# Dense attentions: vector and scalar work pair by pair, later stores, and bias products ahead of the score products

### What is the reference?

```python
s_loc = einsum('bhqd,bhkcd->bhqkc', q_r, k_band) * scale + bias        # neighbourhood attention
s_ctx = einsum('bhqd,bhld->bhql', q_r, k_ctx) * scale
p = softmax(concatenate([s_loc, s_ctx], axis=-1), axis=-1)
out = einsum('bhqkc,bhkcd->bhqd', p_loc, v_band) + einsum('bhql,bhld->bhqd', p_ctx, v_ctx)
...
s = einsum('bhqd,bhkd->bhqk', q_blk, k) * scale                        # dense (latent) attention
out = einsum('bhqk,bhkd->bhqd', softmax(s, axis=-1), v)
```

### Which lines change?

In the two dense attentions, three orders change. TensorE makes the bias products of a pair first, opening the accumulation, and adds the scores to them (the "A" attention keeps the scores first). ScalarE takes both exponentials of the next pair, then both copies of this pair, and stores a pair's result two steps later instead of one. VectorE takes maxima and scaling of one pair before it goes to the next, where it used to take the maxima of the next pair before the second scaling of this one.

```diff
@@ TensorE, scores(p)
+                    def biases(start):
+                        for u in us:
+                            bank, bias = score_bank(u0 + u, L), units[u]["bias"]
+                            if bias is not None:
+                                mm = pe.matmul(bank[:, 0:bias.shape[-1]], IDENT, bias, start=start, stop=not start,
+                                               skip_group_check=start)
+                                if not start:
+                                    mm.then_inc(scores_ready, 1)
+                    bias_first = L != "A"
+                    if bias_first:
+                        biases(True)
                     for u in us:
                         bank, x = score_bank(u0 + u, L), units[u]
-                        mm = pe.matmul(bank[:, 0:x["nk"]], x["q"], x["k"], start=True, stop=x["bias"] is None)
-                        if x["bias"] is None:
+                        alone = x["bias"] is None
+                        mm = pe.matmul(bank[:, 0:x["nk"]], x["q"], x["k"], start=alone or not bias_first,
+                                       stop=alone or bias_first, skip_group_check=bias_first and not alone)
+                        if alone or bias_first:
                             mm.then_inc(scores_ready, 1)
-                    for u in us:
-                        bank, bias = score_bank(u0 + u, L), units[u]["bias"]
-                        if bias is not None:
-                            pe.matmul(bank[:, 0:bias.shape[-1]], IDENT, bias, start=False, stop=True
-                                      ).then_inc(scores_ready, 1)
+                    if not bias_first:
+                        biases(False)
@@ ScalarE, attention
                 for p in range(n_pairs):
-                    for u in (2 * p, 2 * p + 1):
-                        if p + 1 < n_pairs:
-                            expo(u + 2)
-                        copy_turned(u)
+                    if p + 1 < n_pairs:
+                        expo(2 * p + 2)
+                        expo(2 * p + 3)
+                    copy_turned(2 * p)
+                    copy_turned(2 * p + 1)
                     if merge_next and p == n_pairs - 2:
                         split(f"{L}gate000", first_chunk(L))
-                    if p:
-                        store(p - 1)
+                    if p >= 2:
+                        store(p - 2)
+                store(n_pairs - 2)
                 store(n_pairs - 1)
@@ VectorE, attention
-                for u in range(4):
+                for u in range(0, len(units), 2):
                     maxima(u)
-                normalise(0)
-                normalise(1)
-                for u in range(2, len(units), 2):
+                    maxima(u + 1)
                     normalise(u)
-                    if u + 2 < len(units):
-                        maxima(u + 2)
-                        maxima(u + 3)
                     normalise(u + 1)
```

### What does the profiler show before the change?

The page is one execution under the profiler, slowest core; times in us unless marked ns, Lnnn a source line. Parts: engine busy times, 40 slices in busy tenths (PEclk is TensorE's granted clock), DMA queues, the critical chain, the costliest instruction groups (busy, mean ns, idle before and its releaser), DMA issues.

```text
span 1925.1 us, 29352 instructions
## 1 busy us (share of the span) xinstructions
PE 1850.5 (96%) x11598; PEld 1492.5 (78%) x11598; DVE 1177.3 (61%) x2047; ACT 891.1 (46%) x1553; POOL 104.5 (5%) x156
## 2 busy tenths in 40 slices
PE   7999989988999999999999999999999999999999
PEld 6789844444977654788888888888887658999999
DVE  6777742325624466578976766666654565677665
ACT  6564421214555477633235432232356586456543
POOL 0000012221000000001100000011000000000000
PEclk9999999999999999999999999999999999999999
DMA  9546799999333002156634544566633014554554
GB/s 337 189 138 220 275 398 413 413 413 352 119 131 103 23 1 88 45 176 207 208 115 148 164 146 146 167 206 200 203 111 119 22 45 129 179 179 158 189 176 132
DMA packets 199257, 345.52 MB, mean 179 GB/s; under 512 B 14096, under 2 KB 158736, under 8 KB 185936
## 3 DMA queue, kind: packets, MB, share of 16 engines
q1 hardware_dynamic: 177024, 284.88, 42.6%
q0 software_dynamic: 21952, 57.97, 9.0%
q10 hardware_dynamic: 144, 0.79, 0.1%
HBM read 392.86 MB, written 1.05 MB: 205 GB/s over the span
## 4 chain that ended last, share of the span: by engine, by line
PE 78%; DVE 9%; DMA 7%; ACT 3%; issue 2%; SPq 0%; DVEq 0%; ACTq 0%
PE PS L900 20%; PE PS L902 20%; PE PS L901 20%; PE PS L1071 3%; DMA SCR<-in_w_exp 3%; PE PS L1322 3%; DVE JUNK L2380 2%; DMA ring<-in_w_exp 2%; PE PS L1089 2%; PE PS L1106 2%; DVE CR L2073 2%; PE PS L1305 1%; DMA LC<-in_w_mod 1%; PE PS L1350 1%; PE PS L1077 1%
## 5 line engine op out<-in xcount | busy, mean ns | idle before, releaser
L2073 DVE TENSOR_TENSOR CR<-ring,CR 128x1024 fp32r<-128x1024 f32 x328 | 400.0, 1222 | 262.6 <-ACT CR L1573 250.8
L900 PE MATMUL PS<-HX,CR 128*128 128x256 f32 (+2 forms) x1544 | 509.2, 330 | 14.6 <-DVE HX L2120 6.8
L902 PE MATMUL PS<-HX,CR 128*128 128x256 f32 (+2 forms) x1544 | 499.9, 324 | 0.0
L901 PE MATMUL PS<-HX,CR 128*128 128x256 f32 (+2 forms) x1544 | 499.9, 324 | 0.0
L1573 ACT ACTIVATE CR<-ring 128x1024 fp32r<-128x1024 f32 x328 | 344.6, 1052 | 289.1 <-PE PS L902 288.1
L900 PEld LDWEIGHTS PS<-HX,CR 128*128 128x128 f32 (+1 forms) x1544 | 295.2, 191 | 44.5 <-issue 15.8
L900 PE MATMUL PS<-AR,CR 128*128 128x256 f32 (+1 forms) x992 | 322.7, 325 | 5.8 <-DVE CR L2073 3.9
L901 PE MATMUL PS<-AR,CR 128*128 128x256 f32 (+1 forms) x992 | 321.4, 324 | 0.0
L902 PE MATMUL PS<-AR,CR 128*128 128x256 f32 (+1 forms) x992 | 321.4, 324 | 0.0
L901 PEld LDWEIGHTS PS<-HX,CR 128*128 128x128 f32 (+1 forms) x1544 | 295.3, 191 | 24.8 <-issue 2.4
L902 PEld LDWEIGHTS PS<-HX,CR 128*128 128x128 f32 (+1 forms) x1544 | 295.0, 191 | 22.6
(11 more groups left out here) (287 smaller groups left out, 2427.2 us busy)
## 6 DMA issues: line engine op xcount, KB each, us to landing
ring<-in_w_in SPq DMA_DIRECT2D x66, 1024.0 KB, 5.4
ring<-in_ffn_w SPq DMA_DIRECT2D x64, 1024.0 KB, 5.4
A<-in_w_exp SPq DMA_DIRECT2D x25, 1024.0 KB, 17.4
HXW<-in_w_exp SPq DMA_DIRECT2D x25, 1024.0 KB, 16.8
LC<-in_w_mod POOLq DMA_DIRECT2D x48, 512.0 KB, 3.8
BR<-in_w_mod POOLq DMA_DIRECT2D x48, 512.0 KB, 3.7
ring<-in_w_exp SPq DMA_DIRECT2D x22, 1024.0 KB, 15.9
SCR<-in_w_exp SPq DMA_DIRECT2D x22, 1024.0 KB, 16.3
```

Of the source, the lines that this page charges most:

```text
L900: pe.matmul(bank, wh, xh, start=start, stop=False, skip_group_check=skip)
L901: pe.matmul(bank, wh, xl, start=False, stop=False, skip_group_check=skip)
L902: return pe.matmul(bank, wl, xh, start=False, stop=stop, skip_group_check=skip)
L2073: dve.tensor_tensor(lo, src, hi, ALU.subtract).then_inc(lo_done, 1)
```

### How long did it take before?

| | |
|---|---|
| median of 3 runs | 1928.34 us (1927.16 to 1929.03) |
| the profiled execution's own time | 1926.91 us |
| its span | 1925.1 us |
| granted TensorE clock, mean | 0.993 of full speed |
| PE (TensorE matmuls) busy | 1850.5 us, 96% |
| DVE (VectorE) busy | 1177.3 us, 61% |
| ACT (ScalarE) busy | 891.1 us, 46% |
| four stretches with the dense attentions | 652 to 709, 744 to 798, 1503 to 1541, 1567 to 1604 us |
| PE busy in these four | 52.03, 52.31, 34.36, 35.37 us |

### What was expected?

TensorE was taken to bound the four attention stretches, busy 174 of 186 us, so only its idle time could return. The terms 3.4 + 2.6 + 1.5 - 0.5 = 7.0 us gave 1921.3 us, between 1916.0 and 1926.5.

### What happened to the run time?

The edit saved 0.71% of the run time.

The changed kernel took 1915.24 us (median of 4 runs, 1912.56 to 1915.92) against 1928.68 us for the kernel before: a ratio of 0.9929, with a 95% interval of 0.9916 to 0.9943, or 13.4 us less. The profiled execution took 1914.98 us, its span was 1913.2 us and the mean granted TensorE clock 0.992 of full speed, as before (0.993).

The account below looks back on a forecast made before the run.

Parts of the forecast that it names:

- VectorE's order gives 7.5 us: Dense attentions: scaling ahead of the next maxima readies probabilities earlier, returning TensorE's idle time: 3.4, 2.6 and 1.5 us.
- 3.4 in steady pairs: Some 14 steady biased pairs: the second unit's transposes no longer wait, about 0.24 us back in each, 3.4 us.
- 2.6 at starts: Starts of both neighbourhood attentions: first transposes wait behind two maxima fewer, about 1.3 us each, 2.6 us.
- 1.5 in pairs with 256 keys: Pairs with 256 keys: short waits of the transposes for VectorE and ScalarE give back another 1.5 us.
- The copies behind both exponentials cost 0.5 us: Starts and ends: the next pair's transposes need copies now standing behind both exponentials, a loss of about 0.5 us.
- Bias first is neutral: TensorE's bias products ahead of the scores: claimed to neither gain nor lose time.
- What TensorE loses is passed on to the end: Four attention stretches: TensorE's lost time reaches the kernel's end, since the chain of waits behind them runs mostly over TensorE.
- The rival: All 48 pairs: late copies release transposes 0.3 us late, 14 us loss against 7 us gain, 1935 us; slower given 0.07.

### Why was the prediction wrong?

The prediction was 1921.3 us, between 1916.0 and 1926.5; the kernel took 1915.24 us, a gain of 13.4 us where 7.0 were forecast. The direction and the main mechanism were right: before the change, VectorE did the second scaling of a pair only behind both maxima of the next pair, and TensorE's transposes waited for it. The pairs ran on a ring: scores and bias products, maxima, second scaling, transposes of the next pair, each waiting for the step before, in 4.32 us a pair where TensorE's own work takes 4.17 us (as measured without the wait). This is the main cause of the gain. With VectorE's new order alone the kernel took 1921.98 us against 1928.84, and the four stretches with dense attentions became 7.8 us shorter; ScalarE's order alone (both exponentials before both copies, later stores) made them 1.4 us shorter and the bias products first alone 4.5 us longer, all three together 13.3 us shorter. What the prediction missed is what the other two orders give once VectorE's has opened the ring: 4.3 us and 1.3 us of these stretches, where it had a loss of 0.5 us and nothing.

Point by point:

- *VectorE's order gives 7.5 us (3.4 in steady pairs, 2.6 at starts, 1.5 in pairs with 256 keys).* Measured alone: 7.8 us. That the sum came out is luck, for its parts did not. The steady biased pairs gave 1.2 us and not 3.4: before, each neighbourhood attention has four steps of 4.32 us, eight in all and not 14, and a step fell to 4.17 us, by 0.15 us and not 0.24. The time of transposes without a wait had been taken from the latent attention, where 128-row products follow them (0.93 us); before the 64-row scores of the neighbourhood attention they take 1.02 us. The starts gave 5.1 us and not 2.6 (from the first product to the third pair's transposes 14.50 us fell to 11.97 us in both attentions): the second pair's transposes had waited as well, which the prediction left out, as this row of the kernel before shows. The other 1.5 us are the 256-key pairs and the latent attentions, 0.5 us of it in layer 1, which has no pairs with 256 keys.

```profile
663.23 0.66 PE L1089 MATMUL PS<-CST,SCR 128*128 128x128 f32 x4 [1.11 <-DVE SCR L2162]
```

- *The copies behind both exponentials cost 0.5 us.* This is the step that failed. On top of VectorE's order ScalarE's order gained 4.3 us (stretches of 207.31 against 211.56 us; medians of 1918.78 against 1921.98 us): 2.5 us from the exponentials together, and 1.8 us more from the later stores, for which the prediction had no term. It asked only what the new order delays, the copies; it did not ask what the old order delayed, the second exponential, behind a copy of 0.37 us. In pairs with 256 keys VectorE's order alone exposed this as the next ring (maxima, first exponential, copy, second exponential, second scaling, next maxima), of 2.25 us; with the exponentials together it is 1.98 us. In the latent attention with 256 keys the step of a pair went from 2.28 to 2.04 us in the same way; the prediction looked there only at pairs with 512 keys, which indeed stayed at 3.77 us.
- *Bias first is neutral.* Neither alone nor together. Alone it made the kernel slower, 1935.44 us, because the pair ran on the ring and both units' scores now end together, 0.23 us later for the maxima; the period grew to 4.55 us. Of the 4.5 us in its stretches 1.5 us came from elsewhere: TensorE's granted clock fell to 0.50 for 3.4 us in one place. With the ring open, bias first shortens TensorE's own work by 0.20 us a pair (4.17 to 3.97 us), and the whole kernel gains 1.3 us in the stretches; by the medians it is 3.5 us (1918.78 to 1915.24), with intervals that overlap.
- *What TensorE loses is passed on to the end.* Right within the noise of the rest: the stretches became 13.3 us shorter, the medians 13.4 us and the two profiled executions 11.9 us.
- *The rival, copies 0.3 us late in all 48 pairs and 1935 us.* It did not happen: in the pairs with 512 keys the copies end 1.7 us ahead of the next transposes (666.64 and 668.39 us), and over all attentions the transposes wait 1.9 us for copies, where it was 2.4 us. That time came out once, but for the other reason above, with bias first alone.

One more reading misled. The table of waits of TensorE's matmuls gave 10.2 us for the transposes in the kernel before, in 16 waits, and the short pairs were given 1.5 us of it. After the change it still gave 3.2 us for the transposes and 0.7 us for the values, so some 6 us left the table while 13.3 us left the stretches. The table counts idle time between the modelled ends of matmuls; in the kernel before it has 11 waits of the transposes for VectorE, while the same table for the weight loads has 24. A pair of the latent attention with 256 keys is one that it misses: its weight loads waited 0.26 us for VectorE while its matmul row shows four transposes of 0.90 us and no idle time.

### What carries over to other kernels?

When several engines hand the work of neighbouring tiles round, take one period from the timeline and follow the dependences from an instruction back to itself in the next period. The steps always add up to the period; it is a ring if each of them starts as soon as the one before it allows, and the test is to move one step off it. An engine that is busy 90% of the time can still be the one that waits. A ring is opened where an engine does the next tile's work ahead of this tile's last step, and when it is open look for the next ring before the gain is summed. Reorderings are not additive: one that shortens an engine's work but lets the first result of a pair come later loses time on the ring (about 2.9 us of the stretches here) and gains it when the ring is open (1.3 us).

### What was not expected of the hardware?

- The order of products on TensorE has a price of its own. Transposes, scores of 64 rows, bias products and values take 4.17 us a pair in this order and 3.97 us with the bias products ahead of the scores, with the same instructions and no wait of the matmuls in either. The rows show where (0.93 for 1.02 us behind the transposes, 0.95 for 1.06 us behind the bias products); what in the engine causes it was not tested.
- The first projections behind the attentions of layer 0 up to the first score of layer 1 took 703.70 us before and 705.20 us after, and 703.2 to 704.5 us in the six other kernels, though none of them changes anything there. This is not explained. In the same way the first neighbourhood attention began between 652.3 and 656.4 us in the eight profiled executions. Single spans are thus good to a few microseconds only, and lengths of stretches were compared instead.
- Behind two equal waits of 2.06 us in one execution (bias first alone) TensorE's granted clock stayed at 1.00 once and fell to 0.50 for 3.4 us once, which cost 1.5 us. What decides between them was not tested.
- A bias of 256 columns can open a bank for 512 columns of scores. The Trainium skill, page "PSUM — Partial Sum Buffer", section "PSUM: the matmul accumulator", says that the first product of a group clears the written-marks of the whole 2 KiB bank, and that a later one overwrites where the mark is clear. The rows have the two shapes (128x256 for L1074, then 64x512 for L1084); the marks themselves no row shows.
